# An eighth 2 MB place for the expert weights, taken in turn, and the next layer's first modulation blocks moved out of the router's gap

## The chip, the cores and the metric

The kernel runs on one core of a Trainium2 chip. The metric is the device time of one execution in microseconds (us). Before the change the median of three runs is 1817.55 us (1817.52 to 1817.79). The profile is of one execution more, which took 1818.94 us.

## The reference

One inference step of a four-layer trunk over two streams of 128 tokens (a context stream and a latent stream, D = 1024), all in float32. Layer l mixes tokens in its own way: 0 Fourier mixing, 1 neighbourhood attention, 2 a gated MLP over 128-position chunks, 3 a bidirectional Mamba-2 scan. Each is followed by a mixture of 16 experts. Every sub-layer has an RMS norm, a shift and scale computed from a conditioning vector, and a gated residual add:

```
mod = silu(cond) @ ada_w[l] + ada_b[l]            # six vectors of D for each stream: shift, scale, gate; twice
h   = rmsnorm(x) * (1 + scale) + shift            # before the mixer, and again before the experts
x   = x + gate * mixer_l(h)
x   = x + gate2 * sum over the token's 2 experts of  w_e * (silu(h @ w_gate[e]) * (h @ w_up[e])) @ w_down[e]
```

The two experts of a token come from a router: the best of 4 groups, then the best two of 4 experts in it. Expert weights are 1024 x 512 (gate, up) and 512 x 1024 (down), so each matrix has 2 MB; 16 experts x 3 matrices are 48 blocks, 100.7 MB a layer. The outputs are both streams after a last norm, the attention's keys and values, and the scan's states.

## The kernel before

**Weights.** All large weights come from HBM in blocks of 2 MB, by DMAs that the SyncE queue (SP) issues in one fixed order (`ISSUE`). TensorE (PE) uses them in nearly the same order (`LOADS`). `places()` gives each block a place (`ROOM`) in SBUF and says whose place it takes (`BEFORE`). There are four ring places (`RING`), free for any block; places 4 and 5 in the upper part of a scratch area, the arena, which the mixers use too; and place 6, which is two halves, `gate[:, 0]` and `acc`, free from the mixer's residual add (`h_ready`) to the end of the layer's experts. SP waits, for each block in its turn, until the block before it in its place has been used (`slot_done`, line 395) and, for the first block of a layer in places 4 to 6, until the mixer has left the area. What stands behind a waiting load waits too. `arrive(k)` is PE's wait for a block.

**Names of blocks.** `Ax.r.q`: quarter q of round r (0 to 2) of layer x's modulation weights; a round gives two of the six vectors, and round 0 is the shift and scale that the layer's first norm needs. `Qj`, `Ij`, `Xj`, `Zj`: the mixers' input projections; `Oj`: their output maps. `Gp.e`, `Up.e`, `Dp.e`: gate, up and down matrix of pair p (0 to 7) of experts.

**Expert stage.** Tokens are gathered into 64 slots for each expert, two experts (a pair) at a time. PE's order for pair x is: gate product of x, up product of x (both `pair_rows`, line 1124, 16 products of 512 columns each), down product of x-1 (`down_product`, line 1165, with the transposes of x's activations inside), gather of x+1 (line 1106), scatter of x-1 (line 1186). The last pair has its down product by itself, and its two D blocks hold rows of both experts, so that the first block is enough for the first half. `xg` (gathered tokens) and `ysb` (down results) have two buffers.

**Router's gap.** Between a layer's mixer and its first gate product lies a chain of small work: logits (line 734), folded and turned (lines 741, 747), selection on VectorE (DVE), counts (line 1064), and the gather of pair 0 (line 1089). In layers 1 and 2 PE also does the four products of the next layer's round 0 there (`ada_slot`, line 673, and the bias at line 681), and turns the result (`ada_turned`, line 696) behind the first up product.

**Rounds 1 and 2** of a layer's modulation are products between the mixer's projections (`late_ada`, `EVICTED`, `TURNED` say behind which); in layer 1 round 2 lies in the attention loop.

**Order of loads at an expert stage's start.** Layers 1 and 2: the round-0 blocks of the next layer take the ring first, and G0 goes to places 4 and 5. The fallback for more than 64 tokens on an expert (`spilled`) is not taken with these inputs.

Of the kernel before, what the change touches and what calls it, by code (L numbers as in the profile page):

```python
# [77 lines left out]
def mixed(n, mains, lead=()):  # L78
# [10 lines left out]
    ada_names(1, (0,)) + mixed(1, [f"Q{j}" for j in range(6)]) + ada_names(1, (2,)) + ["O0", "O1"] + ada_names(2, (0,)),  # L89
    mixed(2, [f"I{j}" for j in V_FIRST]) + [f"O{j}" for j in range(4)] + ada_names(3, (0,)),  # L90
# [25 lines left out]
assert sorted(ISSUE) == list(range(len(LOADS)))  # L116


def places():

    room, before, use = [None] * len(LOADS), [None] * len(LOADS), [0] * len(LOADS)
    last, uses, entered = {}, [0] * (RING + 3), set()
    for k in ISSUE:
        n, w = LOADS[k]
        expert = w[0] in "GUD" and "." in w
        start = AT[n, "G0.0"]
        if n and w in ("G0.0", "G0.1"):
            b = RING + int(w[-1])
        else:
            may = list(range(RING))  # L130
            if n == 0 or expert:
                may += [RING, RING + 1]
            if expert and not w.startswith(f"D{LAST}"):
                may += [RING + 2]

            def age(b):
                if b == RING + 2 and (n, b) not in entered:
                    return AT[n, {0: "A0.2.3", 1: "A2.0.1", 2: "O3", 3: "O3"}[n]] + 0.5
                return last.get(b, -1)
            b = min(may, key=age)  # L140
        entered.add((n, b))
        room[k], before[k], use[k] = b, last.get(b), uses[b]
        last[b] = k
        uses[b] += 1
    return room, before, use
# [4 lines left out]
            for b in range(RING, RING + 3) for n in range(DEPTH)}  # L150
# [14 lines left out]
def build(nc, a, o):  # L165

    ctx = ExitStack()
    with ctx:
# [54 lines left out]
        xg = carve(0, 2, DC, P)  # L223
        onehot = carve(2048, S, P)
        onehot_w = carve(2304, S, P)
        ghT = carve(2560, 3, T)
        ysb = carve(3328, 2, D)
        sgl = carve(5376, 1, FF)
        actv = carve(5888, 1, FF)
        squares = [carve(10240, 1, D), carve(5376, 1, D)]  # L230
        actT = carve(6400, 2, FF // P, P)
# [79 lines left out]
        def slot_half(k, c, h):  # L311

            half = spill_w[h] if ROOM[k] == RING + 2 else rooms[ROOM[k]][:, h * 2048:(h + 1) * 2048]
            return half.rearrange("p (c n) -> p c n", c=c)

        full = [sem(f"ring_full{i}") for i in range(RING + 3)]
# [28 lines left out]
        v_t, v_t_ev, v_y, v_scaled, v_added = sem("v_t"), sem("v_t_ev"), sem("v_y"), sem("v_scaled"), sem("v_added")  # L345
        dve_chain, pool_chain = sem("dve_chain"), sem("pool_chain")
# [43 lines left out]
        def _(sp):  # L390
            def room_free(k):
# [4 lines left out]
                if ROOM[k] >= RING and ISSUE[FIRST_IN[ROOM[k], n]] == k:  # L396
                    if ROOM[k] == RING + 2:
# [1739 lines left out]
```

## Time and profile before

| what | value |
|---|---|
| median of three runs | 1817.55 us |
| profiled execution: device time, span | 1818.94 us, 1816.2 us |
| mean granted clock of TensorE | 0.977 |
| PE busy | 1683.4 us (93%) |
| DVE, ACT, POOL busy | 574.2, 368.4, 99.9 us |
| bytes by DMA | 614.02 MB, mean 338 GB/s |

The span is the time from the first to the last instruction. A granted clock of 1.0 is 2.4 GHz, 0.5 is 1.2 GHz. The page's strip over 40 slices has 423 to 429 GB/s in most of the expert stages and 154 to 342 GB/s in most of the mixers.

### The profile page before, as it was taken

To read this page: it belongs to the slowest core of one execution; us is meant where nothing else is said; L and a number is where in the kernel's file an instruction comes from. 1 tells how busy PE (TensorE), PEld (TensorE's weight loads), DVE (VectorE), ACT (ScalarE), POOL (GpSimd) and SP (SyncE) were. 2 spreads that over 40 slices of the span, in tenths; PEclk is the share of its full clock that TensorE was granted. 3 is DMA by queue.
4 is the path that set the end of the run, shared out by engine and by line. 5 is a ranking of instruction groups with operands and counts; after the bars stand their busy time and mean duration, and the time that the engine had idled before them with its cause. 6 is when DMAs were issued, how large, how long until landed. Compare 5 with 4: busy or idle time off the path is not lost.

```text
span 1816.2 us, 20123 instructions
## 1 busy us (share of the span) xinstructions
PE 1683.4 (93%) x8242; PEld 847.7 (47%) x8242; DVE 574.2 (32%) x1325; ACT 368.4 (20%) x703; POOL 99.9 (6%) x151
## 2 busy tenths in 40 slices
PE   5979999989999999899999999989999999799994
PEld 3443333367544333334864433335786644433331
DVE  1142323310533323130032332315234982423223
ACT  2131101111331111120202111112322751311111
POOL 0000000000000000000000000000002950000000
PEclk8989999989999999999999999999999999899998
DMA  9979999986859999998545999998864676599992
GB/s 390 377 327 427 427 426 427 412 323 247 320 215 424 428 428 425 397 371 342 190 185 224 417 428 424 429 423 312 324 223 156 154 229 248 201 428 425 428 425 119
DMA packets 94078, 614.02 MB, mean 338 GB/s; under 512 B 7744, under 2 KB 8016, under 8 KB 51744
## 3 DMA queue, kind: packets, MB, share of 16 engines
q1 hardware_dynamic: 87040, 585.73, 79.3%
q0 software_dynamic: 6944, 26.96, 4.7%
q8 instruction: 69, 1.13, 0.2%
q14 instruction: 25, 0.20, 0.0%
HBM read 608.34 MB, written 4.33 MB: 337 GB/s over the span
## 4 chain that ended last, share of the span: by engine, by line
PE 65%; DMA 22%; DVE 6%; ACT 3%; issue 3%; SPq 0%; POOL 0%; DVEq 0%; POOLq 0%; ACTq 0%
DMA ring<-in_moe_w_down 14%; PE psum L609 13%; PE psum L1165 13%; PE psum L602 12%; PE psum L1124 12%; PE psum L673 4%; DMA acc<-in_moe_w_down 3%; PE psum L1186 3%; DMA ring<-in_ada_w 1%; PE psum L1089 1%; DMA arena<-in_moe_w_down 1%; PE psum L1144 1%; DMA ring<-in_na_w_qkv 1%; DVE arena L1933 1%; ACT arena L1520 1%
## 5 line engine op out<-in xcount | busy, mean ns | idle before, releaser
L1124 PE MATMUL psum<-ring,arena 128*64 128x512 f32 x1152 | 329.2, 594 | 0.0
L602 PE MATMUL psum<-at,ring 128*128 128x256 f32 x1024 | 225.6, 382 | 8.2 <-DMA ring<-in_na_w_qkv 8.2
L602 PEld LDWEIGHTS psum<-at,ring 128*128 128x128 f32 x1024 | 195.2, 191 | 36.3 <-issue 9.7
L1165 PE MATMUL psum<-ring,arena 128*64 128x512 f32 x624 | 179.5, 603 | 22.9 <-DMA ring<-in_moe_w_down 18.1
L1124 PE MATMUL psum<-arena 128*64 128x512 f32 x624 | 197.1, 594 | 0.6 <-DMA arena<-in_moe_w_up 0.6
L1124 PEld LDWEIGHTS psum<-ring,arena 128*64 128x64 f32 x1152 | 103.8, 137 | 153.4 <-issue 153.4
L609 PE MATMUL psum<-ring,at 128*128 128x512 f32 (+1 forms) x416 | 172.4, 569 | 0.4 <-DVE at L1846 0.4
L1993 DVE TENSOR_TENSOR arena<-arena,psum 128x512 f32<-128x512 f32 x32 | 33.5, 1047 | 365.9 <-PE psum L1124 365.9
L1186 PE MATMUL psum<-arena 128*128 128x512 f32 x256 | 118.4, 605 | 11.4 <-ACT arena L1520 9.0
L609 PEld LDWEIGHTS psum<-ring,at 128*128 128x128 f32 x416 | 75.2, 190 | 85.9 <-issue 83.5
L609 PE MATMUL psum<-ring,arena 128*128 128x512 f32 x256 | 111.3, 592 | 0.0
L2002 DVE TENSOR_TENSOR outtmp<-psum,gate 128x512 f32<-128x512 f32 x128 | 87.1, 680 | 72.2 <-PE psum L1186 72.2
L1780 DVE COPY_PREDICATED arena<-of_late,psum 128x512 f32<-128x512 int32 x56 | 40.7, 727 | 218.4 <-ACT arena L1513 216.8
L1165 PEld LDWEIGHTS psum<-ring,arena 128*64 128x64 f32 x624 | 54.1, 138 | 109.0 <-issue 109.0
L1124 PEld LDWEIGHTS psum<-arena 128*64 128x64 f32 x624 | 61.9, 137 | 86.9 <-issue 86.9
L673 PE MATMUL psum<-ring,condT 128*32 128x512 f32 x768 | 94.2, 627 | 7.2 <-DMA ring<-in_ada_w 6.6
L1165 PE MATMUL psum<-arena 128*64 128x512 f32 x272 | 90.6, 595 | 0.0
L2006 DVE TENSOR_TENSOR hid<-hid,outtmp 128x512 f32<-128x512 f32 x128 | 88.6, 692 | 4.4
L1542 ACT ACTIVATE arena<-psum 128x512 f32<-128x512 f32 x32 | 19.1, 597 | 323.6 <-PE psum L1144 323.6
L1186 PEld LDWEIGHTS psum<-arena 128*128 128x128 f32 x256 | 46.0, 189 | 70.0 <-issue 45.9
L609 PEld LDWEIGHTS psum<-ring,arena 128*128 128x128 f32 x256 | 48.2, 190 | 58.4 <-issue 58.4
L1106 PEld LDWEIGHTS psum<-arena,xn 128*128 128x128 f32 x448 | 50.2, 141 | 34.9 <-issue 33.7
(290 smaller groups left out, 1659.6 us busy)
## 6 DMA issues: line engine op xcount, KB each, us to landing
ring<-in_ada_w SPq DMA_DIRECT2D x48, 2048.0 KB, 11.9
ring<-in_moe_w_up SPq DMA_DIRECT2D x39, 2048.0 KB, 18.5
ring<-in_moe_w_down SPq DMA_DIRECT2D x39, 2048.0 KB, 21.4
ring<-in_moe_w_gate SPq DMA_DIRECT2D x33, 2048.0 KB, 16.5
arena<-in_moe_w_gate SPq DMA_DIRECT2D x23, 2048.0 KB, 18.3
arena<-in_moe_w_down SPq DMA_DIRECT2D x17, 2048.0 KB, 18.4
arena<-in_moe_w_up SPq DMA_DIRECT2D x16, 2048.0 KB, 22.6
ring<-in_ssd_w_in SPq DMA_DIRECT2D x12, 2048.0 KB, 9.4
```

The costliest lines, as they stand in the source:

```text
L602: last = nc.tensor.matmul(dst, slot(k)[:, c, m * P:(m + 1) * P], src[:, c, :], start=(c == 0), stop=(c == nk - 1))
L609: last = nc.tensor.matmul(dst, src[:, c0 + c, s * P:(s + 1) * P], slot(k)[:, wc0 + c, 0:cols], start=(start and c == 0), stop=(stop and c ...
L673: last = nc.tensor.matmul(ps[7][32 * g:32 * g + 32, :], condp[:, 2 * q + c, :], slot_rows(k)[:, c, g * SLOT_COLS:(g + 1) * SLOT_COLS], sta ...
L1106: last = nc.tensor.transpose(bank(4 + s, 4, P)[:, cc, :], xn[:, s, c * P:(c + 1) * P], onehot[:, s, :])
L1124: last = nc.tensor.matmul(ps[b][e * CAP:(e + 1) * CAP, :], rows, slot_half(k + e, 4, h)[:, c, :], start=(h == 0 and c == 0), stop=(h == 1 ...
L1165: last = nc.tensor.matmul(ps[6 + j][e * CAP:(e + 1) * CAP, :], actT[:, x % 2, 2 * h + c, e * CAP:(e + 1) * CAP], rows[:, c, j * SLOT_COLS: ...
L1186: nc.tensor.matmul(ps[row_bank(x, i)][:, :], ghT[:, x % 3, s * P:(s + 1) * P], ysb[:, x % 2, j * SLOT_COLS:(j + 1) * SLOT_COLS], start=Tru ...
L1542: A(actT[:, x % 2, :, :], bank(2, 4, P), ACT.Copy).then_inc(actT_ev, 1)
L1780: V.copy_predicated(xg[:, x % 2, 4 * t:4 * t + 4, :], of_late[:, :, :].rearrange("p e j -> p (e j)").unsqueeze(1).to_broadcast([P, 4, P]), ...
L1993: V.tensor_tensor(actv[:, 0, :].rearrange("p (c q) -> p q c", c=FF // P), turned(sgl[:, 0, :]), turned(ps[1]), ALU.mult)\
L2002: V.tensor_tensor(outtmp[:, j, :], ps[row_bank(x, i)][:, :], gate[:, 1, s, cols], ALU.mult).then_inc(out_scaled, 1)
L2006: last = V.tensor_tensor(hid[:, s, cols], hid[:, s, cols], outtmp[:, j, :], ALU.add)
```

## The change

- A place 7 (`TURNS`) of two halves: 2048 columns of the arena, freed by giving `xg` and `ysb` one buffer instead of two, and the modulated tokens `at`. It is open once the tokens have been turned (`tok_mm`). The fallback now turns its tokens back from `xn`.
- Expert blocks take the eight places in turn, beginning with the ring: block i of a stage's 48 lies where block i-8 lay. The last eight blocks of a stage are G7, U7, D6, D7, and D6 and D7 lie in places 7, 6, 4 and 5.
- The loads of a stage begin with U1.0, U1.1 (places 4 and 5), then G0 and U0 (ring), then G1.1, G1.0 (places 6 and 7), then in order of use. In layer 0 U1.1 comes behind U0.
- G0's two blocks are cut by rows: block 0 has the first half of the rows of both experts. Each frees its place by itself.
- Round 0 of layers 2 and 3 leaves the gap. A2.0 takes the place of A1.2 in layer 1's attention, A1.2 moves behind the projections Q2 and Q3, and A3.0 goes behind the fourth and fifth projection of layer 2.
- POOL loads the last norm's weights (`final_g`) after the last up product instead of the one before, since they lie where `xg` is.

```diff
 def late_ada(n):
     if n == 1:
-        return [], {0: rest[0:2], 1: rest[2:4]}
+        return [], {0: rest[0:2], 1: rest[2:4], 2: rest[4:6], 3: rest[6:8]}
+    if n == 2:
+        after = ada_names(3, (0,))
+        return rest[:3], {0: rest[3:4], 1: rest[4:6], 2: rest[6:8], 3: after[0:2], 4: after[2:4]}
...
-EVICTED = {1: {1: (1, 1)}, 2: {0: (2, 1), 2: (2, 2)}, 3: {0: (3, 1), 2: (3, 2)}}
-TURNED = {1: {2: (1, 1)}, 2: {1: (2, 1), 3: (2, 2)}, 3: {1: (3, 1), 3: (3, 2)}}
+EVICTED = {1: {1: (1, 1), 3: (1, 2)}, 2: {0: (2, 1), 2: (2, 2), 4: (3, 0)}, 3: {0: (3, 1), 2: (3, 2)}}
+TURNED = {1: {2: (1, 1), 4: (1, 2)}, 2: {1: (2, 1), 3: (2, 2), 5: (3, 0)}, 3: {1: (3, 1), 3: (3, 2)}}
...
+BY_ROWS = (("G", 0), ("D", LAST))
 def issued(n):
+    first = ["U1.0", "U1.1", "G0.0", "G0.1", "U0.0", "U0.1", "G1.1", "G1.0"]
     if n == 0:
-        return ada_names(0, (0,)) + ["O0", "O1"] + ada_names(0, (1, 2)) + MOE
-    if n == 1:
-        return MIX[1][:-4] + ["A2.0.0", "A2.0.1", "G0.0", "G0.1", "A2.0.2", "A2.0.3"] + MOE[2:]
-    if n == 2:
-        return MIX[2][:-4] + ["G0.0", "G0.1"] + MIX[2][-4:] + MOE[2:]
-    return MIX[n] + MOE
+        first = ["U1.0", "G0.0", "G0.1", "U0.0", "U0.1", "U1.1", "G1.1", "G1.0"]
+        return ada_names(0, (0,)) + ["O0", "O1"] + ada_names(0, (1, 2)) + first + MOE[8:]
+    return MIX[n] + first + MOE[8:]
...
+GATED, TURNS, ROOMS = RING + 2, RING + 3, RING + 4
 def places():
+            if "." in w and w[0] in "GUD":
+                if turn is None:
+                    turn = sorted(range(RING), key=lambda b: last[b]) + [TURNS, GATED, RING, RING + 1]
+                b = turn[(k - AT[n, "G0.0"]) % ROOMS]
+            elif n == 0 and w[0] == "O":
+                b = RING + int(w[1])
+            else:
+                b = min(range(RING), key=lambda r: last.get(r, -1))
...
-        xg = carve(0, 2, DC, P)
+        xg = carve(0, DC, P)
-        ysb = carve(3328, 2, D)
+        ysb = carve(2304, 1, D)
...
+            elif ROOM[k] == TURNS:
+                half = (arena[:, 5376:7424], at[:, :, :].rearrange("p c t -> p (c t)"))[h]
...
+                    elif ROOM[k] == TURNS:
+                        sp.wait_ge(tok_mm, 4 * (n + 1))
...
-            pool.wait_ge(slot_done, AT[DEPTH - 1, f"U{LAST - 1}.1"] + 1)
+            pool.wait_ge(slot_done, AT[DEPTH - 1, f"U{LAST}.1"] + 1)
...
-                    pe.wait_ge(mod_ready, 3 * n + 2)
+                    pe.wait_ge(mod_ready, 3 * n + 3)
-                    ada_slot(1, "A1.2.0")
+                    ada_slot(1, "A2.0.0")
...
                 stream_logits(n, 0)
-                if n in (1, 2):
-                    for q in range(2):
-                        ada_slot(n, f"A{n + 1}.0.{q}")
                 stream_folded(n, 0)
...
                 stream_tokens(n, 1)
-                if n in (1, 2):
-                    for q in range(2, QUARTERS):
-                        ada_slot(n, f"A{n + 1}.0.{q}")
...
                 def pair_rows(x, w, b):
+                    by_rows = (w, x) in BY_ROWS
                     arrive(k)
-                    arrive(k + 1)
+                    if not by_rows:
+                        arrive(k + 1)
                     for h in range(2):
+                        if h and by_rows:
+                            arrive(k + 1)
...
                     else:
-                        if n in (1, 2):
-                            ada_turned(n + 1, 0)
                         gather(1, 0)
...
+                    modulation(n, 2)
+                    modulation(n + 1, 0)
```

## Rows read from the trace of the kernel before

**Rows 1.** The page, part 1: busy us, share of span, instructions, by engine.
```profile
PE 1683.4 (93%) x8242; PEld 847.7 (47%) x8242; DVE 574.2 (32%) x1325; ACT 368.4 (20%) x703; POOL 99.9 (6%) x151
```

**Rows 2.** The page, part 5: the down product's group with its idle time.
```profile
L1165 PE MATMUL psum<-ring,arena 128*64 128x512 f32 x624 | 179.5, 603 | 22.9 <-DMA ring<-in_moe_w_down 18.1
```

**Rows 3.** Chain in order of time, layer 0's expert stage: start us, us, what.
```profile
125.28 13.91 PE psum L1124 x64
...
142.18 13.88 PE psum L1124 x64
156.06 3.43 PE psum L1165 x16
...
183.47 3.43 PE psum L1165 x16
...
276.63 21.41 DMA ring<-in_moe_w_down
...
306.05 21.46 DMA ring<-in_moe_w_down
327.64 3.65 PE psum L1165 x16
```

**Rows 4.** The same chain, expert stages of layers 1, 2 and 3.
```profile
557.73 13.88 PE psum L1124 x64
575.52 13.88 PE psum L1124 x64
...
761.64 5.29 PE psum L1165 x16
...
1011.59 13.88 PE psum L1124 x64
...
1215.53 3.65 PE psum L1165 x16
...
1569.08 13.91 PE psum L1124 x64
...
1772.80 3.65 PE psum L1165 x16
```

**Rows 5.** SyncE's timeline, layer 3: start us, us, line, transfer (block U1.1).
```profile
1576.14 0.33 SPq L410 DMA_DIRECT2D arena<-in_moe_w_up  x1
```

**Rows 6.** The transfers issued in that moment: count, KB each, us to landing.
```profile
arena<-in_moe_w_up SPq DMA_DIRECT2D x1, 2048.0 KB, 8.1
```

**Rows 7.** Windows (length; PE, PEld, DVE, ACT, POOL busy; clock; DMA): gaps, two mixers' projections.
```profile
101.03:125.21 24.18, 14.78 (x108) 13.11 (x107) 15.19 (x72) 8.88 (x16) 0.00 (x0) 0.72 0.94 394
535.25:557.66 22.41, 19.65 (x203) 13.55 (x203) 15.18 (x72) 9.01 (x16) 0.00 (x0) 0.92 0.96 393
987.84:1011.52 23.68, 20.92 (x204) 14.81 (x203) 15.19 (x72) 9.03 (x16) 0.00 (x0) 0.86 0.96 395
1543.84:1569.01 25.17, 15.71 (x107) 14.04 (x107) 15.25 (x72) 8.98 (x16) 0.00 (x0) 0.66 0.44 169
371.73:466.30 94.57, 94.57 (x426) 65.94 (x427) 4.54 (x5) 7.24 (x11) 1.61 (x3) 0.98 0.68 259
793.00:930.00 137.00, 136.33 (x638) 86.72 (x639) 13.17 (x35) 24.22 (x40) 4.28 (x8) 0.99 0.72 269
```

**Rows 8.** PE's timeline, layer 1's gap: two of the four products, and the bias.
```profile
535.71 3.62 PE L673 MATMUL psum<-ring,condT 128*32 128x512 f32 x32
...
547.97 1.06 PE L681 MATMUL psum<-biasT,mats 96*32 96x128 f32 x32
```

**Rows 9.** Chain in order of time, start of layer 1 (blocks Q0 and Q1).
```profile
354.05 17.55 DMA ring<-in_na_w_qkv
371.73 16.09 PE psum L602 x64
...
391.39 14.01 PE psum L602 x64
```

**Rows 10.** ACT's timeline at the start of layer 1: the modulated tokens.
```profile
363.96 2.90 ACT L1310 ACTIVATE at<-psum,modt,gsc 128x128 f32<-128x128 f32 x8 [1.63 <-DVE gsc L1625]
```

More of the change, by code:

```diff
@@ L88 @@
     ada_names(0, (0, 1)) + ["O0"] + ada_names(0, (2,)) + ["O1"],
-    ada_names(1, (0,)) + mixed(1, [f"Q{j}" for j in range(6)]) + ada_names(1, (2,)) + ["O0", "O1"] + ada_names(2, (0,)),
-    mixed(2, [f"I{j}" for j in V_FIRST]) + [f"O{j}" for j in range(4)] + ada_names(3, (0,)),
+    ada_names(1, (0,)) + mixed(1, [f"Q{j}" for j in range(6)]) + ada_names(2, (0,)) + ["O0", "O1"],
+    mixed(2, [f"I{j}" for j in V_FIRST]) + [f"O{j}" for j in range(4)],
     mixed(3, [f"X{j}" for j in range(8)], ["DT"]) + [f"Z{j}" for j in range(4)] + [f"O{j}" for j in range(4)],
@@ L115 @@
 ISSUE = [AT[_n, _w] for _n in range(DEPTH) for _w in issued(_n)]
 assert sorted(ISSUE) == list(range(len(LOADS)))
+GATED, TURNS, ROOMS = RING + 2, RING + 3, RING + 4
 def places():
     room, before, use = [None] * len(LOADS), [None] * len(LOADS), [0] * len(LOADS)
[L122 to L144, printed above, removed]
+    last, uses = {}, [0] * ROOMS
+    for n in range(DEPTH):
+        turn = None
+        for w in issued(n):
+            k = AT[n, w]
+            if "." in w and w[0] in "GUD":
[6 more added lines that the diff above has]
+                b = min(range(RING), key=lambda r: last.get(r, -1))
+            room[k], before[k], use[k] = b, last.get(b), uses[b]
+            last[b] = k
+            uses[b] += 1
@@ L149 @@
 FIRST_IN = {(b, n): min((i for i, k in enumerate(ISSUE) if ROOM[k] == b and LOADS[k][0] == n), default=None)
-            for b in range(RING, RING + 3) for n in range(DEPTH)}
+            for b in range(RING, ROOMS) for n in range(DEPTH)}
 VECS = [("g1", DEPTH * DC), ("g2", DEPTH * DC), ("ada_b", DEPTH * NMOD * DC), ("cond", DC * S),
@@ L311, in slot_half @@
         def slot_half(k, c, h):
-            half = spill_w[h] if ROOM[k] == RING + 2 else rooms[ROOM[k]][:, h * 2048:(h + 1) * 2048]
+            if ROOM[k] == GATED:
+                half = spill_w[h]
+            elif ROOM[k] == TURNS:
+                half = (arena[:, 5376:7424], at[:, :, :].rearrange("p c t -> p (c t)"))[h]
+            else:
+                half = rooms[ROOM[k]][:, h * 2048:(h + 1) * 2048]
             return half.rearrange("p (c n) -> p c n", c=c)
-        full = [sem(f"ring_full{i}") for i in range(RING + 3)]
+        full = [sem(f"ring_full{i}") for i in range(ROOMS)]
         slot_done = sem("slot_done")
@@ L1122, in pair_rows @@
                             for e in range(2):
-                                rows = xg[:, x % 2, 4 * h + c, e * CAP:(e + 1) * CAP]
-                                last = nc.tensor.matmul(ps[b][e * CAP:(e + 1) * CAP, :], rows, slot_half(k + e, 4, h)[:, c, :],
+                                rows = xg[:, 4 * h + c, e * CAP:(e + 1) * CAP]
+                                block_rows = slot_half(k + h, 4, e) if by_rows else slot_half(k + e, 4, h)
+                                last = nc.tensor.matmul(ps[b][e * CAP:(e + 1) * CAP, :], rows, block_rows[:, c, :],
                                                         start=(h == 0 and c == 0), stop=(h == 1 and c == 3))
-                    last.then_inc(slot_done, 2)
+                        if by_rows:
+                            last.then_inc(slot_done, 1)
+                    if not by_rows:
+                        last.then_inc(slot_done, 2)
                 def gate_product(x):
@@ L1193, in spilled @@
                     pe.wait_ge(out_scaled, 4 * (PAIRS * n + LAST))
+                    for s in range(S):
+                        for h in range(2):
+                            for c in range(4):
+                                last = nc.tensor.transpose(bank(4 + 2 * s + h, 4, P)[:, c, :], xn[:, s, (4 * h + c) * P:(4 * h + c + 1) * P],
+                                                           mat("ident"))
+                            last.then_inc(v_xt, 1)
+                    pe.wait_ge(v_at, 4 * (n + 1))
                     pe.sem_inc(v_y, 1)
@@ L1227, in _ @@
                     if x:
-                        if x == 1 and n in (1, 2):
-                            pe.wait_ge(mod_ready, 3 * (n + 1) + 1)
                         down_product(x - 1, x)
@@ L1519, in y_evicted @@
                     act.wait_ge(slot_done, AT[n, f"D{x}.1"] + 1)
-                    A(ysb[:, x % 2, :].rearrange("p (j n) -> p j n", j=2), psum[:, 6:8, :], ACT.Copy).then_inc(y_ev, 1)
+                    A(ysb[:, 0, :].rearrange("p (j n) -> p j n", j=2), psum[:, 6:8, :], ACT.Copy).then_inc(y_ev, 1)
                 def spilled():
+                    for s in range(S):
+                        for h in range(2):
+                            act.wait_ge(v_xt, 4 * n + 2 * s + h + 1)
+                            A(at[:, 4 * h:4 * h + 4, s * P:(s + 1) * P], bank(4 + 2 * s + h, 4, P), ACT.Copy).then_inc(v_at, 1)
                     with act.Fori(0, E) as e:
@@ L2035, in _ @@
                     activated(x)
-                    if x == 0 and n in (1, 2):
-                        modulation(n + 1, 0)
                     if x < LAST:
```

52 lines of the change are left out of this document (27 added, 25 removed).

## The prediction

> **What bounds the kernel now.** I read the busy times first: PE is busy 93% of the span [rows 1], so most of the time is PE's order of work, and only the holes in it can be won. Next the costliest groups: the down product is the one large group whose idle time is a wait for weights, 22.9 us in all [rows 2]. Then the chain in order of time, to see where in a stage that wait lies. In layer 0's expert stage the first down products stand 27.41 us apart (156.06 to 183.47), with PE work alone between them; the last ones follow the landing of their block (306.05 + 21.46 = 327.51, product at 327.64), and the landings of successive pairs are 29.47 us apart (298.04 to 327.51), which is 4.91 us for each of a pair's six blocks [rows 3]. So PE needs 27.41 us a pair, the loads 29.47; PE lives on what was loaded ahead, and from about the fourth pair on it follows the loads. The other stages end alike [rows 4].
>
> How late that makes each stage: without waits the down product of pair 6 would begin after pair 0, six further pairs and one gate and up product. Layer 0: 125.28 + 16.90 + 6 x 27.41 + 13.88 = 320.52, and it began at 327.64: 7.1 us. With pair 0 at 17.79 in layers 1 and 2 (557.73 to 575.52) and 16.90 in layer 3: 753.86 against 761.64, 1207.72 against 1215.53, 1764.32 against 1772.80, so 7.8, 7.8 and 8.5 [rows 3, 4]. That product is also slower after a wait, 3.65 us against 3.43 for its first half, and 5.29 in layer 1: 2.5 us over the four stages. In all 33.7 us can be won there, and no more, as PE is then the bound.
>
> **The eighth place.** Let T be the start of a stage's gate product. Before, 7 of 48 blocks were there at T in layer 3 and the next, U1.1, was issued only when G0 was done with (1576.14) and landed 8.1 us later [rows 5, 6], at 1584.2 or T + 15.2; D6.1, the 46th, landed at about 1772.7 (its product began at 1772.80), 38 blocks or 188.5 us later, 4.96 each. After, eight blocks lie ready at T: the last load waits for the turned tokens, and from these to T is the larger part of a gap (22 to 25 us [rows 7]), against 8.1 for a load. The ring is then full, and loads follow PE: D0.0 after half of G0 (T + 3.5), D0.1 (T + 6.9), G2 after U0 (T + 13.9), U2.0, the 13th block, after G1 (16.90 + 6.94 = T + 23.8), landing 8.1 later at T + 31.9. From there the place asked for is always free in time, since every block waits for one used eight blocks before, and the stream runs on: D6.1 is 33 blocks later, T + 193.9 at 4.91, T + 195.5 at 4.96. PE wants it at T + 195.2. The earlier D blocks have more slack (D5.1: T + 164.5 to 165.8, wanted at 167.8). So the waits go, nearly to the us, and what is late next is PE itself. Bounds: 33.7 won; or, where the loads in two pieces add as much as 1 us by the stage's end, some 4 less. I take 2 us of remaining waits: -31.7.
>
> The single `xg` and `ysb` add no wait that PE's order does not hold already: a gather comes after the up product that reads `xg` last, a down product after the scatter that reads `ysb`. G0 by rows costs nothing, since its loads land long before T. POOL's later `final_g` starts about T + 195; the end of the stage, about 25 us on, covers a transfer of 0.5 MB (2 MB takes 8.1 [rows 6]); it has nothing behind it but the outputs. SP's new wait for the turned tokens holds the D0 loads behind it, which wait for G0 anyway.
>
> **The ring at a stage's end.** Layer 1's first projection waited for its block: the tokens were ready at 363.96 + 2.90 = 366.86 [rows 10], the product began at 371.73 and ran 16.09 us against Q1's 14.01 [rows 9], as the clock had gone to half. Q0 was issued at 354.05, when A1.0.0 had been used, and took 17.55 us, not 8.1, since earlier round-0 blocks and POOL's loads moved with it. After, the four round-0 blocks go into places that G7 and U7 leave, right behind D7.1 (T + 204): the last is there at about T + 224, and Q0, issued at T + 221.5 (354.05 less 327.64 after the down product), lands by T + 230, 8.1 us after its issue; the tokens come 12.8 us after it. So 4.9 us of wait go, and of the 2.1 of the slow clock some part: between 0 (if POOL's loads come earlier too) and -7.4. I take -6.4.
>
> **Round 0 out of the gap.** Four products and a bias: two pieces of 3.62 us and 1.06, less a little overlap, 8.2 us [rows 8]. They go into stretches where PE is busy 94.57 of 94.57 and 136.33 of 137.00 us [rows 7]: there they cost their whole time, twice, +16.4. (The turn of the result, 0.9, leaves pair 0, 17.79 to 16.90, and comes back in the mixer: 0.) What they free in the gap is nothing: the gaps without them, layers 0 and 3, last 24.18 and 25.17 us, those with them 22.41 and 23.68 [rows 7]. DVE's chain sets the gap, the products filled its holes, and they also kept the clock up: 0.72 and 0.66 without, 0.92 and 0.86 with. So both gaps should become like the other two, 24.7: +2.3 and +1.0. Bounds: +2.3 and +4.3 for the two by the shorter and the longer gap; if the clock stayed up, 0.
>
> The Trainium skill (TensorE: Matmul & The Clock Gate, section "Why this matters for your kernels") says that idle gaps between bursts of products put PE back to its lower clock, and so speaks against emptying a gap. The granted clocks just named agree as far as they go. Taken at full, the rule has the whole gap at 1.2 GHz; that case is the third rival, priced from rows.
>
> **The rest.** The cached keys and values are written out sooner, beside the last round-0 blocks in the attention loop, and A3.0 shares layer 2's projections with the gate's copy. Bounds: 0, and 9.4 us (17.55 less 8.1, a block that met POOL's loads [rows 6, 9]); I take +1, as a megabyte written is a fraction of what Q0 met.
>
> **Sum.** -31.7 - 6.4 + 16.4 + 3.3 + 1.0 = -17.4. In the profiled execution (1818.94) that gives 1801.5; it was 1.4 above the median, so 1800.1 for the median.
>
> **Rivals.**
> 1. The loads stay the bound at the end of the stages, half as long: U2.0 lands 4 us later than I have it, or the stream runs at 5.07 us a block (31.9 + 33 x 5.07 = 199.2). For it: my slack at D6.1 is about zero and one stage's stream ran at 4.96. Against: the issue times come from PE's own steps. Four stages: +16, 1816, no change to be seen.
> 2. Slower: the same mechanism in full. Place 7 comes free or fills so late that the stage still begins with seven blocks, U2.0 lands at T + 40 (in layer 3 it was, by 4.96 a block, T + 40), no wait is won, and the moved products remain: -6.4 + 16.4 + 3.3 + 1 = +14.3 and a little, 1832. It decides from 4.4 us of lateness a stage on (17.4 / 4). Against: the tokens are turned well before T.
> 3. The gap goes cold as a whole. Work of 19.65 - 2 x 3.62 - 1.06 = 11.35 us at 0.92 becomes 20.9 at half clock, against 15.71 in layer 3: 5.2 more than that gap, or 5.7 more than I count (25.17 + 5.2 - 24.7), twice: 1811. Against: layers 0 and 3 have no fillers and were not that cold.
> 4. The moved products cost nothing in the mixers, as DVE or ACT had been the pace there: -16.4, 1784. Against: PE's busy time there has no hole [rows 7], though modelled ends may hide one.
> That the change doesn't do what it says would be rival 2.
>
> **Chances.** Forecast 0.74, with its own range 1794 to 1807: the best of each bound gives -33.7 - 7.4 + 16.2 + 2.3 + 0 = -22.6, the worse ones -29.7 - 4.5 + 16.6 + 4.3 + 3 = -10.3. Rivals 1: 0.07, 2: 0.05, 3: 0.08, 4: 0.06. The range 1792 to 1810 holds most of the first, widened upward for half of a colder gap. A measurement of this kernel can tell 0.2%, 3.6 us: faster are the forecast and rivals 3 and 4, 0.88; rival 1 is no change, 0.07; rival 2 slower, 0.05.
>
> **What would show it.** In the chain after: no wait for down blocks in pairs 3 to 6, steps of 27.41 us to the end, and T to the start of pair 6's down product 195.2 in all four stages; the gaps of layers 1 and 2 at 24 to 25 us with a clock near 0.7; Q0's product within 1 us of its tokens; the two projection stretches 9 us longer with PE full. Wrong: waits of over 1 us at pairs 5 and 6 (rivals 1, 2), a gap over 27 us (3), projections lengthened by less than 5 us (4).

## The result and the profile after

The changed kernel takes 1811.11 us (median of five runs, 1807.70 to 1812.01) against 1817.55 (now five runs too, 1816.91 to 1819.95): ratio 0.9956, 95% interval 0.9942 to 0.9971. It is faster by 6.4 us where 17.4 were forecast, and 1.1 us above the range. The profiled execution took 1811.24, its span 1809.4 against 1816.2 before, 6.8 less, so it can stand for the median.

To find where the rest went, I read the same four moments in each layer of both traces: the first logits (start of the gap), T (start of the gate product), the start of pair 6's down product, and the end of the last scatter, behind which the next mixer starts. Layer 0's mixer is counted from the start of the span. Times in us, before / after:

| layer | mixer, from the last scatter | gap | T to pair 6's down product | from there to the last scatter |
|---|---|---|---|---|
| 0 | 101.03 / 101.11 | 24.18 / 24.08 | 202.44 / 197.12 | 24.49 / 24.50 |
| 1 | 183.11 / 189.22 | 22.41 / 25.42 | 203.98 / 197.38 | 26.13 / 24.49 |
| 2 | 200.07 / 209.17 | 23.68 / 25.52 | 204.01 / 197.57 | 24.49 / 24.49 |
| 3 | 303.82 / 304.30 | 25.17 / 24.24 | 203.79 / 197.42 | 24.49 / 24.50 |

**Stage ends.** The page's costliest groups (part 5: busy, mean ns, idle ahead and its cause) with the down product's two largest groups, by the places of its blocks:

```profile
L1172 PE MATMUL psum<-arena 128*64 128x512 f32 x448 | 115.4, 595 | 7.9 <-DMA acc<-in_moe_w_down 7.7
L1172 PE MATMUL psum<-ring,arena 128*64 128x512 f32 x384 | 87.1, 595 | 0.0
```

Before, two groups of this line had waits, the one of [rows 2] and a smaller one, which the forecast's "22.9 us in all" left out (its 33.7 us came from the chain and did not use that figure):

```profile
L1165 PE MATMUL psum<-gate,arena 128*64 128x512 f32 x64 | 29.0, 595 | 4.7 <-DMA ring<-in_moe_w_down 3.6 <-DMA arena<-in_moe_w_down 1.0
```

So 7.9 us of idle time stand in place of 27.6: waits are left, but smaller. The chain of the kernel after, layer 0's stage, shows where (start us, us, what):

```profile
156.05 3.43 PE psum L1172 x16
...
183.46 3.43 PE psum L1172 x16
...
265.68 3.43 PE psum L1172 x16
...
279.20 13.91 PE psum L1128 x64
294.44 27.73 DMA acc<-in_moe_w_down
322.31 3.65 PE psum L1172 x16
```

The steps of 27.41 us run on to pair 5 (183.46 + 3 x 27.41 = 265.69), where before they broke off at the fourth pair [rows 3]. Only pair 6 waits: its block lands at 294.44 + 27.73 = 322.17, and PE had been ready 1.8 us before. The other stages have the same single wait, 1.90, 1.90 and 2.12 us.

**Start of a stage.** SyncE's timeline after, layer 0, T = 125.19 (start us, us, transfer), and the transfers' landings (issuer, count, KB, us from issue to landing), of the two G2 blocks (issued together at 139.2) and of U2.0's two pieces (149.23 and 149.60):

```profile
128.89 3.76 SPq L415 DMA_DIRECT2D ring<-in_moe_w_down  x2
139.19 0.80 SPq L415 DMA_DIRECT2D ring<-in_moe_w_gate  x2
149.23 0.33 SPq L463 DMA_DIRECT2D arena<-in_moe_w_up  x1
149.60 0.43 SPq L463 DMA_DIRECT2D at<-in_moe_w_up  x1
...
ring<-in_moe_w_gate SPq DMA_DIRECT2D x2, 2048.0 KB, 12.6
...
arena<-in_moe_w_up SPq DMA_DIRECT2D x1, 1024.0 KB, 7.5
at<-in_moe_w_up SPq DMA_DIRECT2D x1, 1024.0 KB, 9.8
```

The issues are where the forecast had them: G2 at T + 14.0, U2.0 at T + 24.0. The landings are not. G2.0 came 10.3 us after its issue and G2.1 14.8 (mean 12.6); U2.0, behind both in one queue, was there at 149.60 + 9.8 = T + 34.2, and at T + 33.5, 34.6 and 33.6 in the other layers, not at T + 31.9. Between D0.1's landing (T + 16.4 here) and G2's the queue nearly ran dry, though G2 had been issued 2.4 us before D0.1 was there: windows of the same stretch (PE, PEld, DVE, ACT, POOL busy; clock; DMA share; GB/s):

```profile
136.00:138.00 2.00, 2.00 (x12) 0.69 (x10) 0.00 (x0) 0.00 (x0) 0.00 (x0) 1.00 0.97 418
...
141.00:142.00 1.00, 1.00 (x11) 0.88 (x9) 0.24 (x1) 0.92 (x2) 0.00 (x0) 1.00 0.70 246
...
146.00:148.00 2.00, 2.00 (x12) 0.72 (x10) 0.00 (x0) 0.00 (x0) 0.00 (x0) 1.00 1.04 434
```

In this layer the second half of the eighth block landed only at T + 5.2, so "eight blocks lie ready at T" held in three stages of four. It cost nothing: D0.0 came at T + 11.5 here and at T + 11.8 to 12.3 in the others.

**Q0.** The chain at the start of layer 1, and POOL's timeline there:

```profile
348.72 14.16 DMA ring<-in_na_w_qkv
363.02 16.81 PE psum L607 x64
...
352.19 0.54 POOL L510 DMA_DIRECT2D arena<-in_rpb_band  x1 [252.24 <-DVE hid L2022]
352.72 0.53 POOL L511 DMA_DIRECT2D arena<-in_cache_kT  x1
353.24 1.19 POOL L512 DMA_DIRECT2D arena<-in_cache_v  x1
```

Q0 took 14.16 us, not 17.55 [rows 9] and not 8.1; its product starts 16.21 us after the last scatter (before 19.60), 2.0 us after its tokens were ready (before 4.9), and still runs 16.81 us, 2.8 more than Q1's 14.01.

**Gaps.** Windows of the four gaps after, columns as above, to be held against [rows 7]:

```profile
101.11:125.19 24.08, 14.67 (x107) 13.18 (x106) 15.18 (x72) 8.97 (x16) 0.00 (x0) 0.72 1.01 423
536.03:561.45 25.42, 16.89 (x108) 15.05 (x107) 15.18 (x72) 8.98 (x16) 0.00 (x0) 0.60 0.66 249
992.49:1018.00 25.51, 16.09 (x107) 14.70 (x107) 15.19 (x72) 8.97 (x16) 0.00 (x0) 0.73 0.63 248
1544.37:1568.61 24.24, 14.77 (x108) 13.11 (x107) 15.24 (x72) 8.88 (x16) 0.00 (x0) 0.72 0.68 262
```

In layers 1 and 2 the products fell from 203 and 204 to 108 and 107, the clock from 0.92 and 0.86 to 0.60 and 0.73, and the gaps grew by 3.01 and 1.84 us, to more than those of layers 0 and 3.

### The profile page after: what moved, and what is told of

It reads as the page before. It is cut to its first block, busy times and chain, and to the rows that moved or that the text cites. A ratio compares the mean times of both kernels' runs of the same rounds, so it can differ in the third digit from the quotient of the medians.

```text
span 1809.4 us, 20157 instructions
## 1 busy us (share of the span) xinstructions
PE 1686.8 (93%) x8242; PEld 851.3 (47%) x8242; DVE 574.1 (32%) x1325; ACT 368.6 (20%) x703; POOL 99.6 (6%) x151
## 4 chain that ended last, share of the span: by engine, by line
PE 76%; DMA 10%; DVE 7%; ACT 4%; issue 3%; SPq 0%; POOL 0%; DVEq 0%; POOLq 0%; ACTq 0%
PE psum L1128 21%; PE psum L614 13%; PE psum L607 12%; PE psum L1172 11%; DMA acc<-in_moe_w_down 6%; PE psum L1193 5%; PE psum L678 3%; DMA ring<-in_ada_w 2%; ACT arena L1531 2%; PE psum L1088 1%; PE psum L1105 1%; PE psum L1151 1%; PE psum L716 1%; DVE arena L1949 1%; DMA ring<-in_na_w_qkv 1%
## 5 line engine op out<-in xcount | busy, mean ns | idle before, releaser
L1128 PE MATMUL psum<-ring,arena 128*64 128x512 f32 x1152 | 252.3, 594 | 0.0
L614 PE MATMUL psum<-ring,at 128*128 128x512 f32 (+1 forms) x416 | 172.8, 570 | 0.4 <-DVE at L1861 0.4
L1128 PEld LDWEIGHTS psum<-ring,arena 128*64 128x64 f32 x1152 | 81.0, 137 | 156.3 <-issue 156.3
L1128 PE MATMUL psum<-arena 128*64 128x512 f32 x512 | 142.6, 594 | 0.0
L1172 PE MATMUL psum<-arena 128*64 128x512 f32 x448 | 115.4, 595 | 7.9 <-DMA acc<-in_moe_w_down 7.7
L1794 DVE COPY_PREDICATED arena<-of_late,psum 128x512 f32<-128x512 int32 x56 | 40.8, 728 | 196.6 <-ACT arena L1524 196.3
L1172 PE MATMUL psum<-ring,arena 128*64 128x512 f32 x384 | 87.1, 595 | 0.0
L1128 PEld LDWEIGHTS psum<-arena 128*64 128x64 f32 x512 | 44.1, 137 | 86.5 <-issue 86.5
L1172 PEld LDWEIGHTS psum<-arena 128*64 128x64 f32 x448 | 35.2, 137 | 79.1 <-issue 78.9
## 6 DMA issues: line engine op xcount, KB each, us to landing
ring<-in_ssd_w_in SPq DMA_DIRECT2D x12, 2048.0 KB, 10.3
```

The lines of the kernel that those rows point to most:

```text
L614: last = nc.tensor.matmul(dst, src[:, c0 + c, s * P:(s + 1) * P], slot(k)[:, wc0 + c, 0:cols], start=(start and c == 0), stop=(stop and c ...
L1128: last = nc.tensor.matmul(ps[b][e * CAP:(e + 1) * CAP, :], rows, block_rows[:, c, :], start=(h == 0 and c == 0), stop=(h == 1 and c == 3))
L1172: last = nc.tensor.matmul(ps[6 + j][e * CAP:(e + 1) * CAP, :], actT[:, x % 2, 2 * h + c, e * CAP:(e + 1) * CAP], rows[:, c, j * SLOT_COLS: ...
L1794: V.copy_predicated(xg[:, 4 * t:4 * t + 4, :], of_late[:, :, :].rearrange("p e j -> p (e j)").unsqueeze(1).to_broadcast([P, 4, P]), bank(5 ...
```

## The experiments

Each is the changed kernel with the edit shown. Medians are given with the ratio to the kernel before on the same chip.

**e1_u0_rows.** U0's two blocks as row halves, so that its first place comes free after half the up product, at about T + 10.4.

```
-BY_ROWS = (("G", 0), ("D", LAST))
+BY_ROWS = (("G", 0), ("U", 0), ("D", LAST))
```

> The changed kernel with U0 cut by rows as G0 is, so that its first block frees its place after half of the product. Theory A (what is left of the waits comes from the restart of the loads: the queue runs dry between D0.1 and G2.0, so the 13th block lands about 34 us after T instead of 31.9, and D6.1 after it): G2.0 is issued at about T + 10.4 instead of 13.9, the 13th block lands at about T + 32, the wait ahead of pair 6's down product falls from 1.8 to 2.1 us to under 0.5 in each stage, 6 to 7 us in all, 1804 to 1805. Rival (the stream's own rate of 4.94 to 4.96 us a block, wherever it starts, sets the end): the four waits stay within 0.3 us, 1811.

Measured: 1804.14 us, 0.9928 (0.9906 to 0.9950). T to pair 6's down product 195.91, 195.87, 196.28, 195.75. Its page, the group of the places that waited:

```profile
L1172 PE MATMUL psum<-arena 128*64 128x512 f32 x448 | 115.3, 595 | 2.6 <-DMA acc<-in_moe_w_down 2.6
```

7.9 us of waits became 2.6. G2's first block was issued 3.4 us sooner and landed 4.9 us behind D0.1 in all four stages, where it had been 5.4 to 7.9 in the kernel after: the hole ahead of it is the cause of most of the waits. 0.5 to 1.0 us a stage are left, where under 0.5 was expected. U2.0 came at T + 32.5 to 33.8, up to 7.6 us behind G2.1; that hole is e9's subject.

**e2_pool_behind_q0.** POOL's three loads of layer 1 wait until Q0 is there.

```
+pool.wait_ge(full[ROOM[AT[1, "Q0"]]], 16 * (USE[AT[1, "Q0"]] + 1))
 pool.dma_start(rpb, a["rpb_band"])
```

> The changed kernel with POOL's three loads of layer 1 held until block Q0 has landed. Theory B (Q0's last packets share the engines with POOL's loads, which is why it took 14.1 us and not 8.1): Q0 lands within 9 us of its issue, its product starts when the tokens are ready, 2 us earlier, and with less idle time the clock may stay up, up to 2 us more; 1807 to 1809. Rival (Q0 is late for the ring blocks ahead of it or for the small packets of its own layout): it still takes 13 us or more and nothing changes, 1811.

Measured: 1809.67, 0.9959 (0.9940 to 0.9979). The issue of Q0 (KB, us to landing) and the chain:

```profile
ring<-in_na_w_qkv SPq DMA_DIRECT2D x1, 2048.0 KB, 8.6
...
358.17 2.56 ACT at L1322 x7
360.73 0.04 issue
360.77 15.77 PE psum L608 x64
```

Without POOL's loads beside it Q0 takes 8.6 us, close to the forecast's 8.1, and its product follows the tokens at once. In the other versions of the changed kernel, with POOL's loads beside it, it took 11.5 to 15.1. The Trainium skill (DMA: Bandwidth & Descriptors, section "Queues, rings and completion order") says that each DMA engine goes round between the queues with work for it, packet by packet; these landings agree with it. In time the edit is worth 1.9 us against the trace after (16.21 to 14.29 from the last scatter to the product) and nothing against e3's and e4's, where Q0's 12.1 and 11.5 us were short enough for the same 14.29; the ratio can't tell it from none.

**e3_fill_gaps.** 16 products of `condp` with `mats` into bank 7 behind the first logits and 16 behind the last tokens, in all four gaps; their result is not used. In the trace each shows as two products with a weight load each.

```
 stream_logits(n, 0)
+filler()
...
 stream_tokens(n, 1)
+filler()
```

> The changed kernel with 2 x 16 products on constants (no part of the result) in each of the four router's gaps, where layers 1 and 2 had the round-0 products before. Theory C (the gap's length beyond 22.4 us is the lower clock after idle time): the gaps go from 24.1, 25.4, 25.5, 24.2 us to 22.4 to 23.7 each with a granted clock of 0.86 or more, 5 to 8 us in all, 1803 to 1806. Rival (the gap is the chain on VectorE alone and PE's clock does not matter): the gaps stay within 0.5 us or grow, 1811 or more.

Measured: 1811.45, 0.9967 (0.9954 to 0.9980): no gain. The gaps, in windows:

```profile
99.00:122.34 23.34, 19.97 (x171) 13.76 (x170) 15.19 (x72) 9.03 (x16) 0.00 (x0) 0.85 1.01 424
535.27:557.29 22.02, 18.65 (x172) 12.43 (x171) 15.18 (x72) 9.02 (x16) 0.00 (x0) 0.92 0.73 288
988.59:1010.79 22.20, 18.83 (x171) 12.61 (x170) 15.17 (x72) 9.01 (x16) 0.00 (x0) 0.92 0.72 285
1541.44:1563.72 22.28, 18.90 (x171) 12.69 (x171) 15.24 (x72) 9.03 (x16) 0.00 (x0) 0.92 0.73 285
```

More products, clocks of 0.85 to 0.92, gaps shorter by 9.4 us in all: that products in the gap hold its clock and shorten it is shown. That this is worth time is not. In this execution 4.9 us went in layer 2's last down product, 1.8 in the waits of pair 6 (197.4 to 198.3) and 3.2 between Q0's product and the logits of layer 1 (176.24 against 173.01); and at 1807.23 it was the fastest of ten, 4.2 below their median.

**e4_round0_home.** Round 0 of layers 2 and 3 is computed in the gaps of layers 1 and 2 again, with its loads, bias, turn and modulation where they were before, and A1.2 is back in layer 1's attention; the eight places stay.

```
 stream_logits(n, 0)
+if n in (1, 2):
+    for q in range(2):
+        ada_slot(n, f"A{n + 1}.0.{q}")
...
```

> The changed kernel with the round-0 products of layers 2 and 3 back in the router's gaps (the eight places, the order by turn and G0 by rows stay; their four blocks again take the ring there). Theory D (the move cost its whole PE time, 9.1 to 9.5 us in each of two mixers and 1.8 to 3.0 us in the gaps, and bought loads that come 5 to 6 us earlier in each of the two stages): mixers of layers 1 and 2 shorter by 9, gaps 22.4 and 23.7, waits for down blocks in those two stages back near 7.8 us each, 1800 to 1803. Rival (the blocks in the ring during the gap are what matters, and eight places do not help while they are there): the waits return and more, over 9 us a stage, 1808 or more.

Measured: 1803.74, 0.9920 (0.9901 to 0.9939). Windows from Q0 (layer 1) or the last scatter (layer 2) to the logits, and of the gaps:

```profile
362.08:525.30 163.22, 159.44 (x848) 100.25 (x849) 38.84 (x95) 33.42 (x101) 5.54 (x8) 0.98 0.73 277
525.30:547.70 22.40, 19.64 (x203) 13.53 (x203) 15.18 (x72) 9.02 (x16) 0.00 (x0) 0.92 0.97 395
775.29:974.82 199.53, 195.31 (x808) 114.01 (x808) 30.82 (x73) 31.11 (x52) 4.29 (x8) 1.00 0.66 246
974.82:995.60 20.78, 18.02 (x204) 11.92 (x203) 14.12 (x66) 9.03 (x16) 0.00 (x0) 1.00 0.96 394
```

Layer 1's stretch from Q0 is 9.8 us shorter than in the kernel after (363.02 to 536.03, 173.01), layer 2's mixer 9.6 (209.17), the gaps 3.0 and 4.7. Against it the ring is held by round 0 during the gap, and T to pair 6's down product is 203.10 and 205.83 in these two layers. So by these two executions the move had cost 26 us (1.0 of the 9.8 is Q0's own product, shorter here) and saved 16 of waits (5.7 + 8.3, and 1.7 in the slower product behind layer 2's wait). Undone, the median is 7 us lower. The spans differ by 9.7: to the 10 of this account Q0 adds 3.0 (1.9 sooner, 1.0 shorter), and layers 0 and 3, which the edit doesn't touch, took 3.7 back in this execution.

**e5_fill_u0.** The edits of e3 and e1 together.

> The changed kernel with both the filler products in the four gaps (sixteen products on constants after the first logits and sixteen after the last tokens) and U0's two blocks as row halves. The fillers alone shortened the gaps by 9.2 us in the trace and gave nothing in the median. Theory F (the loads took it back: an earlier T is an earlier want of pair 6's down block, while U2.0 still comes about 34 us after T): with U0 as row halves the down block comes about 1.4 us earlier, so now most of the gap's gain is kept: the kernel with U0's row halves alone, 1804.1, less 9.2, plus at most 2 for the loads: 1795 to 1797, gaps of 22 to 23.5 us, T to pair 6's down product 195.8 to 197. Rival G (the activity of the fillers is paid back by the clock elsewhere, as in the one stall with 4.9 us at half clock in layer 2's last down product): the gaps are 9 us shorter again, and the median stays at 1803 to 1806, with half-clock rows in a product stream that has none without fillers.

Measured: 1802.91, 0.9916 (0.9902 to 0.9930), no better than e1 beyond the intervals. The gaps were 20.60, 22.22, 22.12 and 22.27 us, 11.8 less than in e1's trace, and T to pair 6's down product 195.7 to 196.6: theory F would have 1795 to 1797, and falls; rival G's 1803 to 1806 is nearer. PE's timeline in layer 2's last down product, and the instruction queue in the window 1219:1222 (packets, MB, share):

```profile
1219.17 1.07 PE L1181 MATMUL psum<-arena 128*64 128x512 f32 x2
1222.38 2.48 PE L1181 MATMUL psum<-arena 128*64 128x512 f32 x6 [2.14 <-issue]
...
q8 instruction: 1, 0.02, 2.3%
```

After two products PE stands for 2.14 us, with nothing that the trace shows to wait for but a 16 KB packet of instructions, and then runs at half clock (0.55 from 1222.4 to 1226); e3 had the same at 1224.12.

**e6_home_u0.** The edits of e4 and e1 together.

> Round 0 back in the gaps of layers 1 and 2 (as before the change), eight places, and U0's blocks as row halves. Theory A (where the queue runs dry behind D0.1 it is the wait for U0's second half that does it): layers 0 and 3 gain 1.3 to 1.6 us each; in layers 1 and 2 the blocks came 4.9 to 5.0 us apart without a hole from the gap on, since the ring was held by round 0 in the gap, so nothing is won there: 1803.7 less 3 = 1801, T to pair 6's down product 195.9 in layers 0 and 3, 203 to 206 in layers 1 and 2. Rival: G2's earlier issue wins in all four stages alike, 1.5 to 3 us each: 1794 to 1798, with 200 to 203 in layers 1 and 2.

Measured: 1799.84, 0.9890 (0.9871 to 0.9909). T to pair 6's down product 196.77, 202.05, 204.50, 196.41: layers 0 and 3 gain 0.5 and 0.9, layers 1 and 2 1.1 and 1.3, less than the rival's. Neither expectation holds: layers 0 and 3 gained less than theory A has it, layers 1 and 2 more than its nothing; the time is between the two.

**e7_seven.** G1's first block, the eighth, is loaded only when G0's product is done. All else stays, the turn of the places and the row halves of G0 too.

```
 sp.wait_ge(tok_mm, 4 * (n + 1))
+sp.wait_ge(slot_done, AT[n, "G0.1"] + 1)
```

> The changed kernel, but the load of G1's first block, the last of the eight, also waits until G0's product is done: seven blocks lie ready at T as before the change, all else stays. Theory E (the eighth block ahead is what takes the waits away): G1.0 is issued at T + 7, lands at T + 16, the blocks behind it 4.9 us apart, U2.0 at T + 40 to 41 instead of T + 34, so D6.1 at T + 203 to 204: 6 us a stage, 1811.1 + 24 = 1833 to 1836, steps of 29.5 from about pair 3 or 4 on. Rival: the places going round and G0 as row halves, which let D0 be issued at T + 3.5, did most of it; then the later G1.0 costs at most its own 4 us once hidden by them: under 2 us a stage, 1811 to 1819.

Measured: 1836.22, 1.0100 (1.0084 to 1.0116), 25 us more than after. Its chain in layer 0:

```profile
211.93 3.43 PE psum L1173 x16
...
239.75 30.26 DMA ring<-in_moe_w_down
270.14 3.65 PE psum L1173 x16
...
299.13 30.01 DMA acc<-in_moe_w_down
329.28 3.65 PE psum L1173 x16
```

The steps are 29.1 and 29.6 us again (270.14 - 211.93 = 58.21 for two, 329.28 - 270.14 = 59.14 for the next two), U2.0 landed at T + 40.2 to 40.6, and T to pair 6's down product is 202.9 to 203.3, as before the change. The block ahead is what removes the waits; places going round and row halves alone remove none.

**e8_after_again.** The changed kernel unaltered.

> The changed kernel once more, unaltered, on the chip of these runs: a second profiled execution, to see which readings of the first repeat. Theory A says that T to pair 6's down product is 197 to 198 in all stages again and U2.0 lands at T + 33.5 to 34.5. Theory B (Q0's landing depends on how POOL's three loads happen to share the queues with it) says that Q0's 14.2 us is one draw: 11 to 14 us here, the product 14.3 to 16.2 us after the last scatter. Theory C says gaps of 24 to 25.5 us with clocks of 0.7 to 0.85. Time 1808 to 1812. Rival: these were particular to one execution, and the stage's 197.4 falls to 195.2 or the gap to 22 to 23 in this one.

Measured: 1812.08, 0.9969 (0.9953 to 0.9984). T to pair 6's down product 196.43, 197.37, 197.48, 197.71, gaps 23.83, 25.35, 25.47, 24.23, Q0's landing 13.2 us and its product 15.23 after the last scatter: the readings repeat within about 1 us. One stretch does not: layer 1's attention, windows 483:495 of this execution and, behind it, of the first.

```profile
483.00:495.00 12.00, 12.00 (x81) 8.13 (x80) 9.19 (x25) 6.68 (x25) 0.00 (x0) 0.57 0.20 72
```
```profile
483.00:495.00 12.00, 10.13 (x96) 6.87 (x98) 10.19 (x31) 7.38 (x31) 0.00 (x0) 1.00 0.51 185
```

The same stretch of code, give or take the 2 to 3 us by which the two executions lie apart: 81 products at a clock of 0.57 against 96 at 1.00.

**e9_first_rows.** U0, G1 and U1 as row halves.

```
-BY_ROWS = (("G", 0), ("D", LAST))
+BY_ROWS = (("G", 0), ("U", 0), ("G", 1), ("U", 1), ("D", LAST))
...
```

What is left out cuts the loads of such blocks in places 6 and 7 by rows too.

> The changed kernel with U0, G1 and U1 as row halves too, so that each of the first eight places comes free after half a product pair. Theory A (the down product of pair 6 waits because the stream of loads has holes at its restart, at G2.0 and again at U2.0): U0's halves closed the first hole; with G1's, U2.0 is issued at T + 20.4 instead of T + 23.8 and comes about 4.9 us behind G2.1, at T + 31 to 32; D6.1 then lands by T + 195, so T to pair 6's down product is 195.2 to 195.5 in all four stages with no idle of over 0.5 us ahead of it: U0's halves alone gave 1804.1 with 0.6 to 1.1 us left a stage, so 1800 to 1802. Rival: what is left is not the restart but the rate of the stream itself, 4.95 us a block: then nothing beyond the 1804 of U0's halves, 195.8 to 196.3 again.

Measured: 1803.41, 0.9923 (0.9906 to 0.9940), T to pair 6's down product 195.13 in all four stages. Its chain in layer 0 and its group:

```profile
214.11 3.43 PE psum L1177 x16
...
296.33 3.43 PE psum L1177 x16
...
323.74 3.43 PE psum L1177 x16
...
L1177 PE MATMUL psum<-arena 128*64 128x512 f32 x448 | 115.2, 595 | 0.0
```

Steps of 27.41 to the end and no idle time: U2.0 landed at T + 31.2 to 32.5, about where the forecast had it, and the rest followed as worked out there. Yet the median is e1's, not 2 us below it. The profiled execution, 1809.45, was the slowest of four, with gaps of 24.5 to 25.5 us at clocks of 0.60 to 0.65 and a layer 1 mixer of 191.79; the runs' spread of 9 us hides what the last waits are worth.

**e10_fill24_u0.** e5 with 24 filler products a gap.

> The filler products once more with U0's row halves, but 24 a gap instead of 32. In both kernels with 32 PE stood still for 2.1 to 2.2 us after the first two products of layer 2's last down product, while a 16 KB packet of the instruction queue moved (1.1 us, from 1219.9), and then ran at half clock: 4.9 us. Theory H (the fillers' own instructions moved that point to the end of a block of instructions, so that the next block was fetched too late): 16 instructions fewer in each of three gaps, 48 in all, put the block's end 48 instructions further on, behind a fetch of about 1 us that has 5 us to come: the stall and its half clock go, the last down product to the last scatter is 24.49 again, and the median falls from 1802.9 to about 1798 to 1800, gaps at most 0.8 us longer. Rival: the stall comes from the clock or the loads (the activity that the fillers added): then it is there again, 29.4, and the time 1802 to 1805.

Measured: 1804.26, 0.9938 (0.9922 to 0.9955). PE's timeline in layer 2's last down product:

```profile
1222.92 7.09 PE L1181 MATMUL psum<-arena 128*64 128x512 f32 x32
```

All 32 products in one run of 7.09 us, and 24.49 from pair 6's down product to the last scatter: the stall of e3 and e5 is gone, as theory H has it (the trace has 96 fewer products and weight loads of PE ahead of this point than e5's, twice the expectation's 48). The time did not: the gaps were 23.12, 23.01, 22.22 and 23.51, 7.2 us less than e1's trace, while layer 1's mixer was 5.1 longer, with a clock of 0.51 from 486 to 498 where e1 had 1.00. As e8 shows such a stretch without fillers, it is not shown that they cause it.

**e11_home_rows_fill03.** e4's and e9's edits, and e3's fillers in layers 0 and 3 only.

> A version put together from what the runs showed: round 0 in the gaps of layers 1 and 2, U0, G1 and U1 as row halves, and 32 filler products in the gaps of layers 0 and 3 only. Round 0 at home with U0's halves alone took 1799.8. By theory A layers 0 and 3 reach 195.2 to 195.8 from T to pair 6's down product (0.6 to 1.2 less each), by theory C their gaps are 1.5 to 3 us shorter each, of which the loads take back some 0.5: 1799.8 less 4 to 6, so 1794 to 1796, if no instruction block is fetched late. Rival: the clock gives back elsewhere what the fillers won, as in the kernels with 32 in all gaps: 1799 to 1801.

Measured: 1799.78, 0.9904 (0.9887 to 0.9920), the rival's time. Layers 0 and 3 reach 195.28 and 195.13 with gaps of 23.37 and 23.55, but layer 2's last down product stalls once more:

```profile
1218.43 2.83 PE L1195 MATMUL psum<-arena 128*64 128x512 f32 x6 [2.07 <-issue]
```

It takes 29.30 us from pair 6's down product to the last scatter, against 26.19 in e4 and e6. The theory's time was for the case without this stall, so the run does not decide between the two. It does decide on the stall itself: the only fillers ahead of that point lie in layer 0's gap, over 1,000 us earlier, and its gaps of layers 1 and 2 are those of e4 and e6, which have no stall, as e9's row halves have none. So it is not the activity of fillers in the gap just before that brings it (e10's rival).

**e12_first_rows_pool.** The edits of e9 and e2: the two steps mended in which the forecast was furthest off.

> The changed kernel with the two steps mended that the forecast had wrong: U0, G1 and U1 as row halves (no wait left at the end of the expert stages) and POOL's three loads of layer 1 behind Q0's landing. If the forecast's sum failed by these two terms and by the gaps alone, it holds now but for the gaps: forecast 1800.1, plus 1.5 for gaps that grew by 4.85 where 3.3 was allowed, less 2 for the waits that were left in the sum: 1799.6, so 1798 to 1802; T to pair 6's down product 195.1 in all stages, Q0's landing 8 to 9 us after its issue, its product 14.3 us after the last scatter. Rival: the median is set by the clock, which the traces show to drop in the attention stage of layer 1 and in the gaps for a different time in each execution, and not by these waits: 1803 to 1805, as with the row halves alone.

Measured: 1802.89 against 1818.99 on that chip, 0.9912 (0.9898 to 0.9926): 16.1 us faster, where the forecast had 17.4. T to pair 6's down product is 195.13, 195.12, 195.13, 195.13; Q0 took 9.6 us, its product began 14.29 after the last scatter; the gaps were 25.45, 25.26, 25.50 and 24.24. The time lies between the theory's and the rival's, 1 us above the one; the gain is within 1.5 us of the sum, with an interval of 2.5 us to either side.

## Why the prediction was wrong, step by step

- **Stage ends, -31.7: wrong in size.** Measured -24.6: the two right columns of the table give -26.4, of which 1.8 is pair 0's turn, which the forecast books elsewhere as well. The mechanism is right (e7), and so is the arithmetic from U2.0 on: 33 blocks at 4.93 to 4.96. The step that failed is "landing 8.1 later at T + 31.9". The 8.1 was the price of one block on an idle queue [rows 6], and D0.0 still had about that (7.8 to 8.6). G2.0 was issued while the end of D0.1 still moved; it took 8.4 to 10.5, and U2.0, behind G2.1, 9.5 to 10.5. That is 1.6 to 2.7 us a stage, with a slack that I had put at "about zero". Half of rival 1's case, a late U2.0, was what happened. e1 removes most of these waits and e9 all of them.
- **Q0, -6.4: wrong in size.** Measured -2.7: the product began 3.4 us sooner (19.60 to 16.21) and ran 0.7 longer (16.81 against 16.09). "8.1 us after its issue" nearly holds without POOL's loads (8.6 and 9.6 in e2 and e12) but not beside them (14.16). I had named that case as the bound and then not taken it. The 1.5 us counted for the slow clock did not come either: even with Q0 in time, in e2 and e12, the product ran 15.77 and 15.75.
- **Round 0 out of the gap, +16.4: right.** From Q0's product to the logits +9.49 in layer 1, of which 0.72 is that product itself and belongs to the term above; layer 2's mixer +9.10; less 0.89 twice in pair 0: +16.1. Undone, -9.8 and -9.6 (e4). Rival 4 is out.
- **Gaps, +3.3: half as large again.** +3.01 and +1.84, 4.85, which lies outside the bounds of +2.3 to +4.3. "Both gaps should become like the other two" is what failed: at 25.42 and 25.52 us they are 0.25 and 0.35 above the longer of the two gaps taken as models, layer 1's with a lower clock than either, 0.60. Rival 3's much colder gap, over 27 us, did not come. "What they free in the gap is nothing" is shown by e3 from the other side: products put in make it shorter.
- **The rest, +1:** -0.5 measured (layer 3's gap -0.9, its mixer +0.5, layer 0 -0.02).

Together: -24.6 - 2.7 + 16.1 + 4.85 - 0.5 = -6.8, the difference of the spans. Of the 10.6 us missed 7.1 are the restart, 3.7 Q0, 1.3 the gaps and the move, less 1.5 of the rest. The range missed for the same reasons: its worse end, 1807, took -29.7 for the stage ends and -4.5 for Q0, though 0 had been named as Q0's bound, and 1810 allowed only 3 more. What the prediction lacked is a row of a restart with several blocks, issued a few us apart: it had one of a single block, and no slack for the difference.

Open: why the fillers' shorter gaps never reached the median (e3, e5, e10). The traces show where they went in single executions. e5 against e1: gaps -11.8; the stall +4.9, layer 1 from Q0's product to the logits +4.8, layer 0's mixer +1.7, the waits of pair 6 +1.6. e10 against e1: gaps -7.2; no stall, and +4.6, +2.1 and +0.9 for the other three. Layer 0's mixer lies ahead of the first filler, so its part is chance (99.0 to 104.2 us over the traces). Layer 1's stretch took 176.2 to 177.6 us in the three kernels with fillers in all gaps and 172.8 to 175.2 in the seven others that have round 0 in the mixers; the clock in its attention differs with it (1.00 in after and e1, 0.51 in e5 and e10, 0.57 in e8, each over 12 to 14 us). That the fillers bring this clock about is not shown, as e8 and e9 had a lower one too without any.

The fastest versions found keep the eight places and put round 0 back into the gap, with U0's row halves (e6, 1799.84) or with those of U0, G1 and U1 and fillers in two gaps (e11, 1799.78): 1.0 to 1.1% faster than before, 11 us faster than the change as made.

## What to carry to other kernels

When a change lets a queue of loads run on without waits, forecast its restart from the place that comes free first, and price the blocks after it by landings at such a restart, not by a lone one: 2 us there come back in every stage when the slack at its end is nil. Work that fills an engine's idle hole is not free to move into a stretch where that engine is full, even if the hole is needed for something else: count what the hole itself loses in clock too. And undo the parts of a change one by one: here the eight places alone gained 13 us (e4), and the move of round 0 gave 7 of them back.

## What the runs showed that I had not expected

- One stretch of code ran at two speeds in two executions of one kernel: layer 1's attention at a granted clock of 1.00 or 0.57, 96 or 81 products in 12 us; medians of versions that differ by 2 us need many runs.
- PE stood for 2.1 to 2.2 us in layer 2's last down product in e3, e5 and e11, and in no other trace; with the half clock behind it that cost 4.9 us in e3 and e5. Ahead of that point the three have 384, 384 and 128 more products and weight loads of PE in the trace than the changed kernel, e10 has 288 more, and every other version of it none. A 16 KB packet of instructions moves 0.5 to 0.8 us after this product's start in all the traces, with the stall or without, so the packet alone is no sign of it. e11's 128 lie in layer 0's gap, over 1,000 us ahead of the product: code added far ahead brought the stall. The Trainium skill (Advanced Engine Details and Errata, section "ISA Cache") has lines of 16 KB, 256 instructions; the 16 KB packets in the trace agree with the size. Counted in such lines, 384 and 128 move the product to the same place, and 288 and 0 to two others. That PE waits there for the fetch of a line is the likely reading; no run isolates it.
- A transfer of 2 MB took 8.6 and 9.6 us where POOL's three loads were held back and, in the changed kernel's other versions, 11.5 to 15.1 beside these loads, issued 3.5 to 4.5 us after it.
